# Hybrid decoder layer on 8 cores: mask and memory loads, gates, maxima and output turns of the stage for a core's own places moved earlier

### What does this kernel compute?

```python
def hybrid_mixer(x, positions, w_in, conv_w, a_log, dt_bias, dn_norm_g, w_br_a, w_br_b, w_mix_out):
    a_qkv, a_z, a_decay, a_beta, b_q, b_k, b_v, gate_a, gate_b = jnp.split(x @ w_in, splits, axis=-1)
    # branch A: gated DeltaNet, 8 heads of 128, chunks of 64
    qkv = jax.nn.silu(causal_depthwise_conv(a_qkv, conv_w))
    ...
    o_a = gated_delta_rule_chunked(dq, dk, dv, g, beta)
    o_a = o_a * lax.rsqrt(jnp.mean(jnp.square(o_a), -1, keepdims=True) + RMS_EPS) * dn_norm_g
    o_a = (o_a * jax.nn.silu(a_z).reshape(hd)).reshape(B, S, DN_V)
    y_a = o_a @ w_br_a
    # branch B: three dilated windows of 4 heads each, merged by their softmax denominators
    o_b = dilated_sliding_window_attention(rope(bq), rope(bk), bv).reshape(B, S, DIL_OUT)
    y_b = o_b @ w_br_b
    h = jax.nn.sigmoid(gate_a) * y_a + jax.nn.sigmoid(gate_b) * y_b
    return h @ w_mix_out

def reference(x, mem, ...):
    x = layer_norm(ALPHA * x + hybrid_mixer(x, ...), ln1_g, ln1_b)
    x = layer_norm(ALPHA * x + memory_cross_attention(x, mem, w_q, w_kv, w_o), ln2_g, ln2_b)
    return layer_norm(ALPHA * x + swiglu_ffn(x, w13, w2), ln3_g, ln3_b)
```

### Which lines change?

The key mask (640 KB) and the memory (two parts of 512 KB) are now loaded ahead of the weight units from `bk` of the second group on, into space that the DeltaNet stage has left; before they were issued at the start of the last stage, ahead of units and amid them. In that last stage ScalarE rounds the memory between the gates z0 and z1, and takes the gates z0, z1 and ga0 after fewer units; VectorE takes the first head's maximum after fewer units; GpSimd splits the memory before it multiplies by z. The DeltaNet output is turned ahead of the last head's values in the projection gb1, not behind them. h is rounded after fewer units, and the products yb wait for fewer. In the DeltaNet stage, the second unit of the attention's values (`V_UNITS + 1`) is rounded and split in the step before the last one. Of the query's projection pieces, two move behind the next piece of the chain, at every head.

```diff
+BESIDE_UNITS = FIRST["bk", 1]
...
-        CUTS = (0, 4, 6, 12, 18, 24, 25, 26, 27, 28, 29, 30, 31, 32, 35, 36, 37, 38, PIECES)
+        CUTS = (0, 4, 6, 12, 18, 24, 25, 26, 27, 28, 29, 30, 31, 32, 33, 36, 37, 38, PIECES)
... (act_step)
             copy_proj(act, h, K, 0)
-            split_round(act, unit(h, 1))
             if h == HEADS:
                 round_unit(k, act, V_UNITS + 2)
+            else:
+                split_round(act, unit(h, 1))
...
                 elif r == 4:
                     split_round(act, unit(h + 1, 0))
+                    if h == HEADS - 1:
+                        round_unit(k, act, V_UNITS + 1)
... (dve_step)
-            split_rest(dve, unit(h, 1))
             if h == HEADS:
                 rest_unit(k, dve, V_UNITS + 2)
+            else:
+                split_rest(dve, unit(h, 1))
...
             split_rest(dve, unit(h + 1, 0))
+            if h == HEADS - 1:
+                rest_unit(k, dve, V_UNITS + 1)
... (attention_inputs, sync)
-            load_units(k, sync, U0 + RAW_SLOTS, END + RAW_SLOTS + SPLIT_SLOTS - 1)
+            load_units(k, sync, U0 + RAW_SLOTS, BESIDE_UNITS)
... (own_places)
-        mask = sb("mask", [P, ALL_KEYS])
...
+        sb("beyond", [P, P + CHUNK // 4])
+        mask = sb("mask", [P, ALL_KEYS])
         turned_p = sb("turned_p", [P, 2 * ALL_KEYS])
...
-        memory = [tiles(x, MEM) for x in (gb[:, :], turned_p[:, ALL_KEYS:ALL_KEYS + D_MODEL])]
+        memory = [tiles(turned_p[:, i * D_MODEL:(i + 1) * D_MODEL], MEM) for i in range(2)]
... (sync)
+            sync.wait_ge(k.chain.t_done, 2 * HEADS)
+            sync.wait_ge(k.chain.t_diagonal, 2 * HEADS)
+            sync.wait_ge(k.chain.kd_done, HEADS)
             sync.dma_start(mask[:, :], a["key_mask"]).then_inc(s.mask_loaded, 16)
-            load_units(k, sync, U0 + RAW_SLOTS + SPLIT_SLOTS - 1, LAST_UNIT["ga0"] + 1)
             for i, part in enumerate(memory):
                 sync.dma_start(part, a["mem_turned"]...[:, mem_tiles[i], :]).then_inc(s.mem_loaded[i], 16)
-            load_units(k, sync, LAST_UNIT["ga0"] + 1, WIDE_UNITS + RAW_SLOTS)
+            load_units(k, sync, BESIDE_UNITS, WIDE_UNITS + RAW_SLOTS)
... (pool: the two splits of the memory move ahead of the wait for z_done)
... (pe)
+            def turn_oa():
+                pe.wait_ge(s.oa_ready, 1)
+                turn_halves("oa", k.oa[:, :, :].rearrange("p h n -> p (h n)"))
             for hh, name in enumerate(("ga1", "gb0", "gb1")):
                 scores(hh + 1)
-                project_beside(name, hh, *own)
-            pe.wait_ge(s.oa_ready, 1)
-            turn_halves("oa", k.oa[:, :, :].rearrange("p h n -> p (h n)"))
+                project_beside(name, hh, *own, between=turn_oa if name == "gb1" else None)
... (act)
-                if hh == 1:
+                if hh == 0:
                     act.wait_ge(s.mem_split, 2)
...
-            gate("z0", z[:, H0], ACT.Silu)
-            gate("z1", z[:, H1], ACT.Silu)
+            splits(LAST_UNIT["z0"] + 4)
+            gate("z0", z[:, H0], ACT.Silu, ahead=4)
+            act.wait_ge(k.w_used, U0)
+            for i, m in enumerate(mem_tiles):
+                act.wait_ge(s.mem_loaded[i], 16 + 16)
+                act.activation(memh[:, m, :], memory[i], ACT.Copy).then_inc(s.mem_rounded, 1)
+            gate("z1", z[:, H1], ACT.Silu, ahead=3)
             exps(0)
...
-            gate("ga0", ga[:, H0], ACT.Copy)
+            gate("ga0", ga[:, H0], ACT.Copy, ahead=4)
             copy_p(0)
             splits(LAST_UNIT["ga0"] + OWN_SLOTS + 1)
-            for i, m in enumerate(mem_tiles):
-                act.wait_ge(s.mem_loaded[i], 16 + 16)
-                act.activation(memh[:, m, :], memory[i], ACT.Copy).then_inc(s.mem_rounded, 1)
...
+            high_halves("oa", th)
             gate("gb1", gb[:, H1], ACT.Copy, ahead=4)
-            high_halves("oa", th)
...
+            splits(LAST_UNIT["yb1"] + 4)
+            high_halves("h", th)
             splits(LAST_UNIT["yb1"] + OWN_SLOTS - 1)
-            high_halves("h", th)
... (dve)
-            rests(LAST_UNIT["z0"] + OWN_SLOTS + 1)
+            rests(LAST_UNIT["z1"])
             dve.wait_ge(s.mask_loaded, 16 + 16)
             soften(0)
...
                 rests(LAST_UNIT[name] + OWN_SLOTS + 1)
+                if hh == 2:
+                    lower_halves("oa", th, tl)
                 scale_o(hh)
-            lower_halves("oa", th, tl)
...
-                product(name, (OWN_SLOTS - 1) - 2 * i)
+                product(name, 4)
                 dve.wait_ge(s.gated, 2)
```

More of the change, by code:

```diff
@@ L1679, in _ @@
             pool.tensor_tensor(k.oa[:, :, :], k.oa[:, :, :], rep(k.dn_g[:, :], HEADS), ALU.mult).then_inc(s.oa_step, 1)
+            for i, m in enumerate(mem_tiles):
+                pool.wait_ge(s.mem_rounded, i + 1)
+                pool.tensor_tensor(meml[:, m, :], memory[i], memh[:, m, :].bitcast(F32), ALU.subtract).then_inc(s.mem_split, 1)
             pool.wait_ge(s.z_done, 1)
@@ L1682, in _ @@
             pool.tensor_tensor(k.oa[:, :, :], k.oa[:, :, :], tiles(z), ALU.mult).then_inc(s.oa_ready, 1)
-            for i, m in enumerate(mem_tiles):
-                pool.wait_ge(s.mem_rounded, i + 1)
-                pool.tensor_tensor(meml[:, m, :], memory[i], memh[:, m, :].bitcast(F32), ALU.subtract).then_inc(s.mem_split, 1)
             pool.wait_ge(s.masked, HG)
@@ L1751, in values, with project_beside @@
                 last.then_inc(s.pv_done, 1)
-            def project_beside(name, hh, xh, xl, **kw):
+            def project_beside(name, hh, xh, xl, between=None, **kw):
                 def first():
@@ L1758, in project_beside @@
                 project(name, xh, xl, middle={1: first, 2: lambda: turn_p(hh, 2)}, **kw)
+                if between is not None:
+                    between()
                 values(hh)
@@ L1933, in _ @@
             exps(2)
-            act.wait_ge(s.mem_split, 1)
             gate("gb0", gb[:, H0], ACT.Copy)
```

### Where does the old version spend its time?

How to read it: one execution, slowest core, us unless ns; L and a number is a source line. 1 busy time by engine, 2 the same in 40 slices (tenths; PEclk the granted TensorE clock), 3 DMA queues, 4 the chain that set the end, 5 groups by cost and what they waited for, 6 DMA issues and landing times.

```text
span 935.4 us, 16159 instructions; the slowest of 8 cores (923.7 to 935.4 us)
## 1 busy us (share of the span) xinstructions
PE 871.4 (93%) x5072; PEld 737.6 (79%) x5072; DVE 624.9 (67%) x976; ACT 507.8 (54%) x910; POOL 62.4 (7%) x68
## 2 busy tenths in 40 slices
PE   5999999999999999999779999999899899979996
PEld 4887888888888888888668788987677698758884
DVE  5466564766748667575654656776796775678887
ACT  5255355554555445455443327546777756656774
POOL 0020020200202002020020000001220000000000
PEclk9999799999999999999979999999999999979998
DMA  8500000101001000011020235555867999289993
GB/s 252 168 25 23 24 23 23 47 14 34 24 23 47 23 23 24 23 46 47 23 68 24 87 95 163 184 172 163 294 219 233 320 334 309 91 275 304 339 319 134
DMA packets 34113, 118.47 MB, mean 127 GB/s; under 512 B 4208, under 2 KB 5616, under 8 KB 34032
## 3 DMA queue, kind: packets, MB, share of 16 engines
q1 hardware_dynamic: 33024, 113.78, 37.4%
q0 software_dynamic: 1008, 3.67, 1.4%
HBM read 116.91 MB, written 0.52 MB: 126 GB/s over the span
## 4 chain that ended last, share of the span: by engine, by line
PE 80%; ACT 5%; issue 5%; DMA 5%; DVE 4%; POOL 0%; ACTq 0%; DVEq 0%; SPq 0%; POOLq 0%
PE PP L229 7%; PE PP L231 7%; PE PP L230 7%; PE PP L250 5%; PE PP L252 5%; PE PP L251 5%; PE DA L857 3%; DMA raw<-in_weights 3%; PE DB L857 2%; PE ai_p L230 2%; PE DC L870 2%; PE ai_p L231 2%; PE ai_p L229 2%; PE DA L543 2%; PE DA L800 2%
## 5 line engine op out<-in xcount | busy, mean ns | idle before, releaser
L224 DVE TENSOR_TENSOR wlo<-raw,whi 128x1024 fp32r<-128x1024 f32 x115 | 142.6, 1260 | 62.6 <-ACT whi L219 60.3
L219 ACT ACTIVATE whi<-raw 128x1024 fp32r<-128x1024 f32 x115 | 118.8, 1054 | 17.8 <-DMA raw<-in_weights 12.7
L229 PE MATMUL PP<-xh,whi 128*128 128x512 f32 (+2 forms) x320 | 126.9, 397 | 1.4 <-ACTq L1205 1.4
L231 PE MATMUL PP<-xh,wlo 128*128 128x512 f32 (+2 forms) x320 | 116.8, 365 | 0.0
L230 PE MATMUL PP<-xl,whi 128*128 128x512 f32 (+2 forms) x320 | 116.3, 363 | 0.0
L250 PE MATMUL PP<-whi,xh 128*128 128x512 f32 x166 | 69.9, 421 | 11.8 <-DVE wlo L224 9.6
L231 PEld LDWEIGHTS PP<-xh,wlo 128*128 128x128 f32 x320 | 61.0, 191 | 9.9
L229 PEld LDWEIGHTS PP<-xh,whi 128*128 128x128 f32 x320 | 61.4, 192 | 8.1 <-issue 1.5
L252 PE MATMUL PP<-whi,xl 128*128 128x512 f32 x166 | 66.7, 402 | 0.0
L251 PE MATMUL PP<-wlo,xh 128*128 128x512 f32 x166 | 66.6, 402 | 0.0
L230 PEld LDWEIGHTS PP<-xl,whi 128*128 128x128 f32 x320 | 61.5, 192 | 6.1
(11 more groups left out here) (414 smaller groups left out, 2078.7 us busy)
## 6 DMA issues: line engine op xcount, KB each, us to landing
raw<-in_weights SPq DMA_DIRECT2D x153, 512.0 KB, 4.9
pr<-in_weights SPq DMA_DIRECT2D x20, 512.0 KB, 9.1
oa<-in_weights SPq DMA_DIRECT2D x10, 512.0 KB, 8.3
qT<-in_weights SPq DMA_DIRECT2D x10, 512.0 KB, 8.7
ga<-in_weights SPq DMA_DIRECT2D x10, 512.0 KB, 7.0
xn<-in_x_frame SPq DMA_DIRECT2D x8, 512.0 KB, 11.5
turned_p<-in_ln_g POOLq DMA_DIRECT2D x3, 512.0 KB, 5.4
turned_p<-in_ln_b POOLq DMA_DIRECT2D x3, 512.0 KB, 7.4
```

Source lines behind the costliest of these rows:

```text
L219: act.activation(split_part(k, u, 0), tiles(k.raw[raw_slot(u)]), ACT.Copy).then_inc(k.w_rounded, 1)
L224: dve.tensor_tensor(split_part(k, u, 1), tiles(k.raw[raw_slot(u)]), split_part(k, u, 0).bitcast(F32), ALU.subtract).then_inc(k.w_split, 1)
L229: pe.matmul(out, w_hi, x_hi, start=first, stop=False)
L231: return pe.matmul(out, w_lo, x_hi, start=False, stop=last)
```

### What were the times without the change?

| | |
|---|---|
| median of 3 runs | 939.68 us (938.92 to 942.1) |
| profiled execution, its own time | 936.43 us |
| its span on the slowest core | 935.4 us |
| TensorE busy | 871.4 us (93%) |
| VectorE busy | 624.9 us (67%) |
| ScalarE busy | 507.8 us (54%) |
| GpSimd busy | 62.4 us (7%) |
| DMA, mean over the span | 127 GB/s, 118.47 MB |
| chain of waits, by engine | TensorE 80%, ScalarE 5%, issue 5%, DMA 5%, VectorE 4% |

### Faster or slower?

Faster: a run takes 1.1% less time than it did.

The changed kernel takes 929.34 us (median of 20 runs) where the kernel before takes 940.48 (20 runs on the same chip). The ratio is 0.9891, 95% interval 0.9867 to 0.9915: 10.3 us faster. In some executions one die of the chip, four of its cores, runs at a lower granted clock and the time is longer; the ratio leaves these out, while the medians count every run. The sum forecast 12.5 us less and 927 us.

What follows compares the result with a forecast made beforehand. The prediction took TensorE to bound the kernel and summed 6.5 (value unit) + 4.5 (three last-stage waits) + 1.5 (wait for h) = 12.5 us, from 939.68 to 927.2 us; it expected 927 us, within 920 to 935.

Steps and rivals of the forecast that it cites:

- The sum: Whole kernel: 6.5 + 4.5 + 1.5 = 12.5 us less, from 939.68 to 927.2 us.
- The value unit split sooner: Last DeltaNet head: the eight transposes follow their input, at most 7.1 us gained, 6.5 us counted.
- The feared cost of the additional rest on VectorE: Step before the last DeltaNet head: extra rest of some 1.2 us on VectorE takes back part of the gain.
- The moved query pieces: Query projection pieces moved at the DeltaNet heads: counted as nothing.
- its way to a slower kernel: Longer head chains, by half a microsecond or more, and last-stage waits for weights: about 942 us; slower given 0.05.
- The last stage: First hundred microseconds of the last stage: of TensorE's 8.4 us of waits, 4.5 us of 5.3 and 1.5 us go.
- The wait for the gate: Last stage: TensorE's 1.9 us wait for the gate that frees its bank goes nearly whole.
- waits for low parts: Last stage: TensorE's 1.8 us wait for a unit's low part goes nearly whole.
- The turn of the DeltaNet output: Last stage: TensorE's 1.6 us wait for the turned DeltaNet output goes nearly whole.
- The wait for h: Last stage: of TensorE's 3.1 us wait for h, 1.5 us counted as gained, since weights arrive late there.

### Why was the prediction right in total and wrong in its terms?

The measured outcome is 10.3 us less (ratio 0.9891, interval 0.9867 to 0.9915). The main cause is the DeltaNet stage: with its two edits alone, the moved query pieces and the second value unit split one step sooner, the kernel took 944.2 us on a chip where the whole change took 949.2; the ratios to the kernel before are 0.9851 (0.9826 to 0.9877) and 0.9891 (0.9864 to 0.9917). The edits of the last stage give nothing there; they cost 4.9 us of the gain. That the total came out so near the forecast is luck: two terms were too small and the third had the wrong sign.

**The value unit split sooner: right, a little too small.** The step said that TensorE's wait of 7.75 us at the last head ends, that the next eight transposes follow their input, and counted 6.5 us. The transposes now start 0.4 us after VectorE begins to make their input, instead of 7.3 us (median of the cores), and the stretch of the last head from that input on fell from 55.0 to 46.8 us, 8.2 us. With the query pieces moved in both runs, splitting the unit sooner took that stretch from 55.5 to 46.8 us and the kernel from 952.9 to 944.3. About 1.3 of the 8.2 us came behind the transposes. The sum had no term for the clock, which can be part of that: with TensorE's idle 7.75 us in it, the head was granted 0.88 in the median of the cores, and 0.96 without. No run separates the two. The feared cost of the additional rest on VectorE in the step before did not show: the six heads ahead take 341.7 us with the pieces alone and 341.8 with both edits.

**The moved query pieces: missed.** The step counted them as nothing, without a reason, and its way to a slower kernel had them lengthen each head's chain by half a microsecond or more. With these pieces alone moved, the six heads between the second and the last took 341.7 us instead of 346.1, 0.73 us less each, and the head before them 0.3: 4.7 us in all. Three pieces stood in TensorE's order ahead of transposes whose input was ready; the transposes began 0.94 us after it, and the chain of every head goes through them. Filling work is free only while it ends before the chain's next input is there. A view of TensorE's waits cannot show this, as TensorE is busy; what shows it is the wait of the engine that reads the result (ScalarE, 1.63 us, then 0.89).

**The last stage: missed, with the wrong sign.** The step took 6 us off four waits of TensorE, 8.4 us in all: for a gate, for a unit's low part, for the turned DeltaNet output and for h, the mixed sum of both branches. From the first scores to h the stage grew by 3.8 us instead, from 88.1 to 91.9; on another chip it took 92.3 us with the whole change and 90.3 with the DeltaNet edits alone. Its parts:

- The wait for the gate went, as forecast. The stretch that held it, from the second head's scores to the first head's values, fell by 4.6 us. TensorE had waited 2.6 to 4.8 us in it, by core: 0.7 to 2.9 for the gate, 0.7 to 0.9 for copies of the turned p, and on five cores 1.2 for a unit's low part; all of these are gone. On one core the granted clock was 0.57 in the four microseconds behind the gate's wait, and matmuls of 0.39 us took 0.63 there, so that a wait cost more than its length.
- The stretch ahead of it, from the first head's scores to the second's, grew by 6.2 us, 5.8 of them in waits for units' low parts. So waits for low parts came where they were to go: 9.6 us in the whole stage on the slowest core, where the kernel before had 1.8. The memory is loaded sooner, so ScalarE rounds it sooner and GpSimd subtracts it sooner, now beside VectorE's splits of the units that TensorE needs next. A split took 2.9 us there instead of 1.2. With GpSimd's two subtractions cut to 4 of 256 columns, a split took 1.2 to 1.4 us and the stretch 15.9 us instead of 20.0; before it was 13.8, so 4.1 of the 6.2 us are shown to be GpSimd's subtractions and 2.1 stay open. The step had asked only whether the loads came sooner, not what work they release, and where that work then runs.
- A new wait of 2.3 us: the second maximum still stood behind two units on VectorE, and ScalarE had moved their rounding behind the gate and the copies of p. VectorE stood idle for 6.54 us. This is read from the trace; no run moved the maximum.
- The turn of the DeltaNet output: its wait fell only from 1.6 to 1.1 us, where it was to go nearly whole. The stretch around it fell by 1.3, in part because a wait of 0.5 to 0.6 us for copies of the turned p went too.
- The wait for h: 1.5 us were counted and none came in these traces; the stretch from the last values to h took 27.4 us where it took 26.6. On three of the eight cores ScalarE stood there for 5.5 to 5.8 us without a loaded unit, and the stretch took 29.1 to 31.5 us; on the other five it took 25.9 to 27.5. On another chip it took 26.6 us with the whole change and 27.2 with the DeltaNet edits alone, so a small gain there is not excluded. In the ten microseconds before that wait DMA was used at 0.50, in the ten that hold it at 0.96 (changed kernel, core 5):

```profile
716.51 1.06 ACT L222 ACTIVATE whi<-raw 128x1024 fp32r<-128x1024 f32 x1 [5.80 <-DMA raw<-in_weights]
```

```profile
700.00:710.00 10.00, 9.94 (x56) 8.27 (x55) 6.13 (x8) 7.80 (x9) 1.05 (x2) 1.00 0.50 107
710.00:720.00 10.00, 6.84 (x28) 5.35 (x28) 4.19 (x5) 3.82 (x4) 0.00 (x0) 0.93 0.96 291
```

That weight may have come late because the raw slots came free late, as the DMA was not full ahead of the wait: between 680 and 725 us the queue that issues the loads waited 29.6 and 12.4 us for VectorE's two kinds of low parts. That reading is from the trace; no run tested it.

So the sum of 12.5 us stood on 6.5 us where 8.2 were, on nothing where 4.7 were, and on 6 us where the stage lost 3.8 up to h. From h to the end the traces show another 1.5 us lost, while on the other chip the whole change and the DeltaNet edits alone took the same 212.2 us there.

### What carries over to other kernels?

Filler work placed into a chain must end before the chain's next input is ready; look for a piece too many not in the busy engine's waits but in those of the engine that reads its result. When a load is moved ahead, follow the work that it releases: which engine does it, when, and beside which instructions of the critical chain. When a unit is moved behind a gate on one engine, the same order has to be made on the engine that takes the other half of that unit, or the wait only changes its name.

### What was not expected of the hardware?

VectorE's subtraction of two SBUF tiles of 128 x 1024 took 2.9 us beside GpSimd's tensor operations and 1.2 us without them. VectorE's addition of scores in PSUM to the mask (1.61 us) and its maximum (1.49 us) ran beside GpSimd between 637.20 and 640.40 and took just as long as in the kernel before. The Trainium skill, "SBUF — State Buffer", section "Who interferes with whom", states that "A DVE instruction with two SBUF inputs contends with a GpSimd instruction that reads SBUF" and that one with at most one such input, outside certain modes, does not. This case's trace agrees, with 2.9 against 1.2 us for the one and 1.61 and 1.49 us unchanged for the others. GpSimd's subtraction of 16 elements per partition still took 1.2 us (2.37 / 2), against 3.35 for 1024 (6.70 / 2).
